# A table turned on the way to HBM, in units of four keys and half the depth in place of two keys and the whole depth

**Profile.** The page is one execution under the profiler, slowest core; times in us unless marked ns, Lnnn a source line. Parts: engine busy times, 40 slices in busy tenths (PEclk is TensorE's granted clock), DMA queues, the critical chain, the costliest instruction groups (busy, mean ns, idle before and its releaser), DMA issues. The chain is left out here.

```text
span 2963.5 us, 26914 instructions
## 1 busy us (share of the span) xinstructions
PE 2215.4 (75%) x9938; PEld 1083.1 (37%) x9938; DVE 1320.5 (45%) x2759; ACT 457.8 (15%) x952; POOL 804.2 (27%) x884
## 2 busy tenths in 40 slices
PE   7976697947747656558997988888889987555554
PEld 4544243714313222225563432222245554222222
DVE  3477343879996777765452212111131232001011
ACT  1322101212211111102131300000021223000000
POOL 2425433458777777770000000000000000000000
PEclk9986798968968777879998999999989998878888
DMA  9989999799999999996451399999971447999997
GB/s 370 402 278 344 376 377 364 257 363 387 377 363 380 390 362 367 365 385 226 160 199 58 149 407 409 410 410 410 407 262 57 143 178 311 409 409 409 410 410 293
DMA packets 294502, 966.19 MB, mean 326 GB/s; under 512 B 22401, under 2 KB 23553, under 8 KB 294273
## 3 DMA queue, kind: packets, MB, share of 16 engines
q1 hardware_dynamic: 182786, 562.20, 48.9%
q0 software_dynamic: 111616, 402.71, 36.3%
HBM read 896.67 MB, written 68.16 MB: 326 GB/s over the span
## 5 line engine op out<-in xcount | busy, mean ns | idle before, releaser
L2435 PE MATMUL ps<-big 128*32 128x256 f32 (+1 forms) x4608 | 584.7, 516 | 212.6 <-DMA big<-in_moe_w_up_dram 77.8
L451 PE MATMUL ps<-big 128*128 128x512 f32 (+3 forms) x1712 | 576.3, 496 | 23.0 <-PEq L339 7.9
L1850 PE MATMUL ps<-big 128*128 128x512 f32 x512 | 322.4, 772 | 218.9 <-ACT big L1868 160.8
L2435 PEld LDWEIGHTS ps<-big 128*32 128x32 f32 (+1 forms) x4608 | 223.2, 133 | 554.0 <-issue 288.9
L451 PEld LDWEIGHTS ps<-big 128*128 128x128 f32 (+1 forms) x1712 | 321.0, 191 | 265.0 <-issue 235.8
L1903 DVE SCALAR_TENSOR_TENSOR big<-big 128x1024 f32<-128x1024 f32 x256 | 313.6, 1226 | 100.1 <-DMA big<-peer_rows,big 95.3
L1803 POOL DMA_INDIRECT big<-in_peer_v_dram,big x256 | 305.3, 1192 | 109.9 <-issue 71.6
L1796 POOL DMA_INDIRECT big<-peer_rows,big x256 | 284.4, 1111 | 98.9 <-issue 76.2
L1850 PEld LDWEIGHTS ps<-big 128*128 128x128 f32 x512 | 114.3, 241 | 394.5 <-issue 210.4
L2552 DVE TENSOR_TENSOR big<-big,ps 128x512 f32<-128x512 f32 (+1 forms) x32 | 17.7, 554 | 494.5 <-issue 362.2
L612 POOL DMA_DIRECT2D peer_rows<-big x256 | 150.0, 593 | 313.0 <-DVE big L624 294.7
(11 more groups left out here) (346 smaller groups left out, 2003.1 us busy)
## 6 DMA issues: line engine op xcount, KB each, us to landing
big<-in_moe_w_up_dram SPq DMA_DIRECT2D x64, 2048.0 KB, 23.5
big<-in_moe_w_down_dram SPq DMA_DIRECT2D x64, 2048.0 KB, 23.7
big<-in_moe_w_gate_dram SPq DMA_DIRECT2D x62, 2048.0 KB, 23.1
big<-in_peer_u_t_dram POOLq DMA_DIRECT2D x64, 1024.0 KB, 12.0
peer_rows<-big POOLq DMA_DIRECT2D x256, 256.0 KB, 7.0
big<-in_ada_w_dram SPq DMA_DIRECT2D x24, 2048.0 KB, 7.9
big<-in_mlstm_w_in_dram SPq DMA_DIRECT2D x12, 2048.0 KB, 18.2
big<-in_w_in_dram SPq DMA_DIRECT2D x8, 2048.0 KB, 18.8
```

The source lines that it names most:

```text
L451: last = pe.matmul(bank(i), lhsT, rhs, start=(j == 0), stop=(j == len(t.pairs) - 1))
L1850: last = pe.matmul(k.ps[:, 4 + 2 * t + half, :], diag[n // 2 % 4], v_buf[n % NV][:, 512 * half:512 * half + 512], start=(n < PER and n % G ...
L2435: last = pe.matmul(k.ps[q * M:q * M + M, bank, 0:W], lhsT(kc), w[c][:, q * W:q * W + W], start=(kc == 0), stop=(kc == C - 1), skip_group_c ...
```

**Timings so far.**

| What | Value |
|---|---|
| time, median of three runs | 2962.58 us |
| the profiled execution | 2965.58 us, span 2963.5 us |
| mean granted TensorE clock | 0.885 |
| TensorE busy | 2215.4 us (75%) |
| VectorE busy | 1320.5 us (45%) |
| GpSimd busy | 804.2 us (27%) |
| bytes moved | 966.19 MB, mean 326 GB/s |

**Task.**

```
out = x + sum over heads h and picks j of gate[h, j] * gelu(h2 . peer_u[idx[h, j]]) * peer_v[idx[h, j]]
```

**Patch.** A unit is now four keys and half the depth, again 1 MB and 64 units. The 32 partitions of group g hold key `4 * (n // 2) + g`, and the unit's half of the depth is `n % 2`. Each key's part is loaded by a transfer of its own (four of 256 KB in place of one of 1 MB; loaded pieces stay at 4 KB), and a partition ends up with 512 floats of a row, so that stored pieces have 2 KB. There are still four stores of 256 KB and two transposes of 128 x 1024 per unit. The table in HBM has the same contents.

```diff
-    PAIR = 2
-    UNITS = PEER_KEYS // PAIR
+    KEYS, PARTS = 4, 2
+    UNITS = PEER_KEYS // KEYS * PARTS
     IN, OUT = 3, 2
...
-        self.u = k.dram["peer_u_t"].rearrange("j p c i -> p j (c i)")
+        self.u = k.dram["peer_u_t"].rearrange("j (h q w) c i -> j h w q (c i)", h=self.PARTS, w=32)
...
-        out = self.rows.rearrange("(m a) (q w) -> q a m w", a=32, q=4)
-        self.out = [out[q] for q in range(4)]
+        self.out = self.rows.rearrange("(j b a) (h r) -> j h a b r", b=4, a=32, h=self.PARTS)
...
-        self.flat = [b.rearrange("p (j n) -> p j n", j=2) for b in buf[0:self.IN]]
-        self.src = [b.rearrange("p (j c i w) -> p j c i w", j=2, c=C, i=4) for b in buf[0:self.IN]]
-        self.dst = [b.rearrange("p (j i c w) -> p j i c w", j=2, c=C, i=4) for b in buf[self.IN:]]
+        self.flat = [b.rearrange("p (q n) -> p q n", q=2) for b in buf[0:self.IN]]
+        self.src = [b.rearrange("p (q c b w) -> p q c b w", q=2, c=C, b=4) for b in buf[0:self.IN]]
+        self.dst = [b.rearrange("p (b q c w) -> p b q c w", q=2, c=C, b=4) for b in buf[self.IN:]]
...
-            pool.dma_start(self.flat[n % self.IN], self.u[:, 2 * n:2 * n + 2, :]).then_inc(self.loaded[n % self.IN], 16)
+            for g in range(self.KEYS):
+                pool.dma_start(self.flat[n % self.IN][32 * g:32 * g + 32], self.u[4 * (n // 2) + g, n % 2])\
+                    .then_inc(self.loaded[n % self.IN], 16)
...
-            for q in range(4):
-                pool.dma_start(self.out[q][:, 8 * m:8 * m + 8], self.dst[m % self.OUT][32 * q:32 * q + 32]
-                               .rearrange("p j i c w -> p (j i) (c w)")).then_inc(self.stored[m % self.OUT], 16)
+            for g in range(self.KEYS):
+                pool.dma_start(self.out[4 * (m // 2) + g, m % 2], self.dst[m % self.OUT][32 * g:32 * g + 32]
+                               .rearrange("p b q c w -> p b (q c w)")).then_inc(self.stored[m % self.OUT], 16)
...
-            dve.wait_ge(self.loaded[m % self.IN], 16 * (m // self.IN + 1))
+            dve.wait_ge(self.loaded[m % self.IN], 64 * (m // self.IN + 1))
...
-            for j in range(2):
-                dve.transpose(self.dst[m % self.OUT][:, j].rearrange("p i c w -> p c i w"), self.src[m % self.IN][:, j])\
+            for q in range(2):
+                dve.transpose(self.dst[m % self.OUT][:, :, q].rearrange("p b c w -> p c b w"), self.src[m % self.IN][:, q])\
                    .then_inc(self.turned, 1)
```

More of the change, by code:

```diff
@@ L1821, in context @@
     def context(sp):
-        sp.wait_ge(rows.turned, rows.PAIR * rows.UNITS)
+        sp.wait_ge(rows.turned, 2 * rows.UNITS)
         sp.dma_start(k.cx, k.dram["ctx_2"][0].rearrange("(a p) d -> p a d", p=P)).then_inc(ctx.cx_loaded, 16)
```

**After the run.** The edit cost 2.3% of the run time.

The changed kernel takes 3032.35 us against 2963.17 us (medians of ten runs each). One of its ten runs was in a slow state (3595.04 us, clock 0.619); without that run it takes 1.0233 times the time before, 95% interval 1.0214 to 1.0252. It is slower by some 69 us, and the range of the prediction ended at 2980. The profiled execution took 3037.01 us, with a span of 3035.3 us and a mean granted clock of 0.867.

What follows compares the result with a forecast made beforehand. It took the transfer engines to bound the first 540 us. Doubled stored pieces give back about 22 us, less a few us for extra loads, with some relief hidden: 20 us net, so 2942 us, range 2895 to 2980.

Steps and rivals of the forecast that it cites:

- the price of the split load: Table's stage, GpSimd's loads: 192 more transfers cost a few us of transfer time; issues of some 115 us mostly hidden.
- The gain that wasn't there: Table's stage, stores: small pieces cost at most some 43 us; pieces of twice the size give back about 22 us.
- What bounds the stage: First 540 us: transfer engines tightest, share 0.98 to 1.03 in most stretches; VectorE waits 121.4 us for stores, on the path.
- The strongest way to the other side: Table's stage: 32-partition loads land later, GpSimd's issues delay stores 0.5 us for each of 64 units; 2995 us; slower 0.23.

**Why the prediction was wrong.**

**The main cause.** The forecast was 2942 us, and the kernel took 3032.35. The loss comes from the loads in transfers of 32 neighbouring partitions. With such loads alone, stores and units as before, the kernel took 3040.63 us (1.027 of before, 1.0242 to 1.0298). With the changed units and 2 KB stores, but one load of 128 partitions, it took 2960.38 us (1.0003, 0.9988 to 1.0018). Loads whose transfers stayed within one half of the partitions were served more slowly: from 37 to 540 us the median load of 256 KB landed after 12.7 us with 32 neighbours and after 12.0 us with every second partition of a half, against 8.4 us when spread over all. They held the transfer engines meanwhile: with the narrow loads alone their share from 300 to 450 us was 1.03 (1.01 before), and they moved 320 GB/s in place of 377.

**The step that failed: the price of the split load.** I charged the 192 extra transfers "a few us" for closing writes and issues, and asked only how many they are, not which partitions each reaches. Measured alone, this term is some 79 us (3040.63 against 2961.43 us). Their number was priced rightly: four transfers of every fourth partition, just as many and as large, took 2966.07 us (1.0013, 0.9999 to 1.0027). Their reach was missing from the sum. The same four transfers, each kept to one half of the partitions (every second one of it), took 3030.19 us (1.0201), so most of the loss comes with the half, and adjacency adds at most a little.

So 32 neighbours and 32 partitions of one half lose 2.7% and 2.0%, 32 spread ones nothing that is clear of noise. By what mechanism the reach counts is not shown. Nor do the runs rule out that part of it lies in HBM, since a load that reaches other partitions also reads other pieces of HBM; only for stores were the partitions changed alone.

**The gain that wasn't there.** I took it that stores cost up to 43 us more than loads because their pieces are small, and that doubled pieces give half back. With the 2 KB stores and one load of 128 partitions, the kernel gained nothing: 2960.38 against 2961.43 us. The page of before already spoke against it. The kernel stores 65,536 pieces of 1 KB, and this line of that page counts packets by size:

```profile
DMA packets 294502, 966.19 MB, mean 326 GB/s; under 512 B 22401, under 2 KB 23553, under 8 KB 294273
```

Only 1,152 packets lie between 512 B and 2 KB, so the profile already counts several pieces of 1 KB in one packet; with pieces of 2 KB the page has the same 294,502 packets. Part of the low rate belongs to the reach of the stores instead: stores from every fourth partition, with pieces of 1 KB as before, took 2954.59 us (0.9967, 0.9949 to 0.9984). The rest of the 43 us has no owner here. It was an average over the whole stage, and a part of that stage in the kernel before contradicts a price on every 1 KB piece. From 50 to 112 us the transfers, with 32 such stores among them, ran at 412 GB/s (all transfers of this stretch, then its stores):

```profile
DMA packets 9450, 25.55 MB, mean 412 GB/s; under 512 B 767, under 2 KB 1791, under 8 KB 9446
...
peer_rows<-big POOLq DMA_DIRECT2D x32, 256.0 KB, 8.5
```

**What bounds the stage was right, and cut the other way.** The prediction had the transfer engines as the tightest resource and VectorE's waits for stores on the path. That is how the loss reached the end: the stage's 177 MB took 573 in place of 503 us, VectorE's waits for stores rose from 121.4 to 238.3 us, and one wait of TensorE, for the end of VectorE's merging and of GpSimd's issues behind it, from 7.0 to 40.5 us. The first gather from the table started 77.2 us later.

**The strongest way to the other side was half seen.** It named loads in 32-partition transfers that land later, but put the delay on GpSimd's issues, 0.5 us per unit, and came to 2995 us. With four transfers of every fourth partition GpSimd issues as much, and nothing clear of noise is lost (2966.07 us). The delay sits in the engines' rate, where it also slows the weights of another queue (from 377 to 299 GB/s, counted over the time in which that queue was served).

**What to carry to other kernels.**

When a load is cut, ask of every new transfer which partitions it reaches, not only how many transfers there are: four spread over all 128 partitions cost nothing measurable here, four of 32 neighbours cost 2.7%. In this stage, whose transfer engines are full (a share of 1.01 from 300 to 450 us before the change), the slowly served loads were paid by all queues: the weights on another queue fell from 377 to 299 GB/s. Before paying for longer pieces, look at the packet sizes: if the short pieces don't show up as short packets, there may be nothing to win. Here 65,536 stored pieces of 1 KB stood beside only 1,152 packets between 512 B and 2 KB, and pieces of 2 KB changed nothing (2960.38 against 2961.43 us).

**What was not expected of the hardware.**

- A share of 1.02 to 1.03 says that the engines are occupied, not that they are at their rate: it stood beside 320 GB/s with narrow loads, 379 with spread ones and 393 with spread stores, all from 300 to 450 us.
- Loads and stores are not alike. Loads into 32 neighbours in place of all partitions cost some 79 us for 64 MB (3040.63 against 2961.43 us); spreading the stores of the same 64 MB gave back only some 8 us (2954.59 against 2962.42 us). The load runs changed the HBM addresses of a transfer too and the store run did not, so part of the difference may lie there.
- The transfers that the change doesn't touch paid no less than those that it does: from 37 to 540 us the median landing of a 2 MB load of projection weights went from 18.5 to 29.1 us. That of a 256 KB store over the whole stage went from 7.0 to 9.1 us, and a 256 KB load of the table landed after 12.7 us when narrow and 8.4 us when spread.
